# Asking for one weight chunk ahead of the index-key stores, and counting single events on shared semaphores

## The diff under test

SyncE issues the two loads of chunk 4 (`C_Q1`) ahead of the store of tile 1 of the index keys, where before it issued them at tile 0 of chunk 3, behind the stores of tiles 0, 1 and 2. The other chunks keep their places. Twelve events that occur once each are counted on three semaphores, one for each engine that signals them (`s_dve_once`, `s_pe_once`, and `s_zero` with one more count), where ten semaphores held them before; a wait names the count at which its event has come.

```diff
+    s_dve_once = sem("dve_once")
+    VECTORS_READY, SOFTPLUS_SUM, HEAD_WEIGHTS_SPREAD, HEAD_WEIGHTS_PLACED, SMP_SCORES, MASKS_READY = 1, 2, 3, 4, 5, 6
+    s_pe_once = sem("pe_once")
+    VECTORS_TURNED, WEIGHT_COLUMN, STATES_TURNED = 1, 2, 3
+    SMP_WEIGHTS_CLEARED, ZEROS_READY, ROUTER_CLEARED = 1, 2, 3
...
             for gi, (c, t) in enumerate(SEQ):
                 name, c0, w = CHUNKS[c]
-                if t == 0 and C_Q0 <= c < NCH - 2:
+                if (c, t) == (C_KW, 1):
+                    load_chunk(C_Q1)
+                if t == 0 and C_Q1 <= c < NCH - 2:
                     load_chunk(c + 1)
...
-            sp.wait_ge(s_zero, 1)
+            sp.wait_ge(s_zero, ZEROS_READY)
...
-            g.memset(WQ[:, :, :], 0.0).then_inc(s_setup, 1)
+            g.memset(WQ[:, :, :], 0.0).then_inc(s_zero, 1)
...
                 if gi == POS[C_K0, 0]:
-                    pe.wait_ge(s_smp_scores, 1)
+                    pe.wait_ge(s_dve_once, SMP_SCORES)
...
-            pe.wait_ge(s_masks_ready, 1)
+            pe.wait_ge(s_dve_once, MASKS_READY)
...
-            act.wait_ge(s_states_turned, 1)
+            act.wait_ge(s_pe_once, STATES_TURNED)
```

More of the change, by code:

```diff
@@ L306, in build @@
     s_smp_values_added = sem("smp_values_added")
-    s_masks_ready = sem("masks_ready")
     s_smp_dots = sem("smp_dots")
@@ L312, in build @@
     s_dots = sem("dots")
-    s_weight_column = sem("weight_column")
     s_smp_p_turned = sem("smp_p_turned")
@@ L318, in build @@
     s_smp_logits = sem("smp_logits")
-    s_smp_scores = sem("smp_scores")
     s_dve_own = sem("dve_own")
@@ L341, in build @@
     s_w_out_products = sem("w_out_products")
-    s_states_turned = sem("states_turned")
     s_attn_normed = sem("attn_normed")
@@ L370, in build @@
     s_block_products = sem("block_products")
-    s_setup = sem("setup")
     s_softplus_act = sem("softplus_act")
-    s_softplus_dve = sem("softplus_dve")
+    s_dve_once = sem("dve_once")
[3 more added lines that the diff above has]
+    SMP_WEIGHTS_CLEARED, ZEROS_READY, ROUTER_CLEARED = 1, 2, 3
     s_std_ready = sem("std_ready")
@@ L377, in build @@
     s_values_loaded = [sem(f"values_loaded_{i}") for i in range(2)]
-    s_vectors_ready = sem("vectors_ready")
     s_v_stored = sem("v_stored")
-    s_vectors_turned = sem("vectors_turned")
-    s_head_weights_placed = sem("head_weights_placed")
     s_chunk_lo = sem("chunk_lo")
@@ L805, in _ @@
             sp.dma_start(TABS[:, :], I["c_before"][:, 128:]).then_inc(s_lnp, 16)
-            sp.wait_ge(s_zero, 2)
+            sp.wait_ge(s_zero, ROUTER_CLEARED)
             with nc.allow_non_contiguous_dma(reason="router weights have short rows"):
@@ L1010, in turn_vectors @@
                     last = tr(PS[:, 6, NV * k:NV * k + NV], VIN[0:NV, 128 * k:128 * k + 128], IDENT[0:NV, 0:NV])
-                last.then_inc(s_vectors_turned, 1)
+                last.then_inc(s_pe_once, 1)
             def transpose_group(gi):
@@ L1024, in kw_products @@
                 if cc == 0:
-                    pe.wait_ge(s_vectors_ready, 1)
+                    pe.wait_ge(s_dve_once, VECTORS_READY)
                     pe.wait_ge(s_chunk_lo, 2 * (C_KW + 1))
@@ L1051, in sample_index_step @@
                 if i == 1:
-                    pe.wait_ge(s_head_weights_placed, 1)
-                    mm(PS[:, 4, 0:BATCH_S], QSEL[:, :], OFB, start=True, stop=True).then_inc(s_weight_column, 1)
+                    pe.wait_ge(s_dve_once, HEAD_WEIGHTS_SPREAD)
+                    mm(PS[:, 4, 0:BATCH_S], QSEL[:, :], OFB, start=True, stop=True).then_inc(s_pe_once, 1)
                 if i < BATCH_S:
@@ L1063, in sample_index_step @@
                         pe.wait_ge(s_z_T_stored, turned(POS[C_Q1, TT - 1]))
-                        pe.wait_ge(s_head_weights_placed, 2)
+                        pe.wait_ge(s_dve_once, HEAD_WEIGHTS_PLACED)
                     pe.wait_ge(s_smp_relu, b_ + 1)
@@ L1296, in _ @@
                 last = tr(PS[0:36, 6 + k // 4, 128 * (k % 4):128 * (k % 4) + 128], OUTC[:, k, :], IDENT)
-            last.then_inc(s_states_turned, 1)
+            last.then_inc(s_pe_once, 1)
             def turn_x1(t):
@@ L1493, in softplus @@
             def softplus():
-                act.wait_ge(s_vectors_ready, 1)
+                act.wait_ge(s_dve_once, VECTORS_READY)
                 lam = VEC[:, :, 7]
@@ L1498, in softplus @@
                 a_(VTMP[:, 1, :], VTMP[:, 0, :], ACT.Exp, scale=-1.0).then_inc(s_softplus_act, 1)
-                act.wait_ge(s_softplus_dve, 1)
+                act.wait_ge(s_dve_once, SOFTPLUS_SUM)
                 a_(VTMP[:, 7, :], VTMP[:, 2, :], ACT.Ln).then_inc(s_softplus_act, 1)
@@ L1854, in _ @@
             low_chunk(1)
-            dve.wait_ge(s_vectors_turned, 1)
-            v.tensor_copy(VEC[:, :, :], PS[:, 6, 0:KB * NV].rearrange("p (k n) -> p k n", k=KB)).then_inc(s_vectors_ready, 1)
-            dve.wait_ge(s_vectors_ready, 1)
+            dve.wait_ge(s_pe_once, VECTORS_TURNED)
+            v.tensor_copy(VEC[:, :, :], PS[:, 6, 0:KB * NV].rearrange("p (k n) -> p k n", k=KB)).then_inc(s_dve_once, 1)
+            dve.wait_ge(s_dve_once, VECTORS_READY)
             v.tensor_scalar(HB[:, :, :], VEC[:, :, 5:7], 0.5, None, ALU.mult)
@@ L1860, in _ @@
             dve.wait_ge(s_softplus_act, 1)
-            v.tensor_scalar(T_(2), T_(1), 1.0, None, ALU.add).then_inc(s_softplus_dve, 1)
-            dve.wait_ge(s_softplus_dve, 1)
+            v.tensor_scalar(T_(2), T_(1), 1.0, None, ALU.add).then_inc(s_dve_once, 1)
+            dve.wait_ge(s_dve_once, SOFTPLUS_SUM)
             link(v.tensor_scalar(T_(3), T_(2), 1.0, None, ALU.subtract))
@@ L1919, in _ @@
             v.tensor_tensor(QSEL[:, :].rearrange("p (h q) -> p h q", h=H), SAMEQ.rearrange("p (h q) -> p h q", h=H),
-                            WI[:, TP, :].unsqueeze(2).broadcast_to([128, H, SEQ_S]), ALU.mult).then_inc(s_head_weights_placed, 1)
-            dve.wait_ge(s_weight_column, 1)
+                            WI[:, TP, :].unsqueeze(2).broadcast_to([128, H, SEQ_S]), ALU.mult).then_inc(s_dve_once, 1)
+            dve.wait_ge(s_pe_once, WEIGHT_COLUMN)
             link(v.tensor_copy(WCOL[:, :], PS[:, 4, 0:BATCH_S]))
-            dve.wait_ge(s_setup, 1)
+            dve.wait_ge(s_zero, SMP_WEIGHTS_CLEARED)
             for b_ in range(BATCH_S):
@@ L1926, in _ @@
                 last = v.tensor_scalar(WQ[:, b_, cs], SAMEQ[:, 0:SEQ_S], WCOL[:, b_:b_ + 1], None, ALU.mult)
-            last.then_inc(s_head_weights_placed, 1)
+            last.then_inc(s_dve_once, 1)
             ob = OFB.unsqueeze(2).broadcast_to([128, BATCH_S, SEQ_S])
@@ L1935, in _ @@
             link(v.tensor_tensor(SC[:, so + 512:so + LK], PS[:, 3, 0:128], OWN[:, 0, :], ALU.mult))
-            v.tensor_tensor(SC[:, so + 512:so + LK], SC[:, so + 512:so + LK], OWN[:, 1, :], ALU.add).then_inc(s_smp_scores, 1)
-            dve.wait_ge(s_smp_scores, 1)
+            v.tensor_tensor(SC[:, so + 512:so + LK], SC[:, so + 512:so + LK], OWN[:, 1, :], ALU.add).then_inc(s_dve_once, 1)
+            dve.wait_ge(s_dve_once, SMP_SCORES)
             v.memset(QDB[:, :, :, :], 0.0).then_inc(s_smp_q_cleared, 1)
@@ L1981, in _ @@
                 last = v.tensor_scalar(RBM[:, b_, :], SAMEQ, OFB[:, b_:b_ + 1], None, ALU.mult)
-            last.then_inc(s_masks_ready, 1)
+            last.then_inc(s_dve_once, 1)
             for j in range(NPAIR + 3):
```

## What the kernel has to compute

```python
z = x @ w_in
q, k, v, qi, ki, wi, xr, gr, ga, gb = jnp.split(z, SPLIT_POINTS, axis=-1)
q = rope(q.reshape(B, S, N_HEADS, HEAD_DIM), pos)
k = rope(k.reshape(B, S, N_HEADS, HEAD_DIM), pos)
...
ki = rope(ki[:, :, None, :], pos)[:, :, 0, :]
...
dots = jnp.einsum('bqhd,bsd->bqhs', qi, ki) * (IDX_DIM ** -0.5)
score = jnp.einsum('bqhs,bqh->bqs', jax.nn.relu(dots), wi)
...                                  # top-256 keys by score, attention over them
...                                  # RG-LRU branch, merge, w_out, LayerNorm1
...                                  # grouped mixture of experts, LayerNorm2
```

## Baseline

| what | value |
|---|---|
| time, median of 3 (lowest to highest) | 1589.61 us (1586.62 to 1592.03) |
| the profiled execution: its time, its span | 1591.06 us, 1589.2 us |
| TensorE matmuls busy | 1492.0 us, 94% |
| TensorE weight loads busy | 1342.3 us, 84% |
| VectorE / ScalarE / GpSimd busy | 874.2 / 530.8 / 466.1 us |
| chain that ended last: PE, DVE, DMA, ACT | 88%, 5%, 3%, 2% |
| mean granted clock of TensorE | 0.972 |

### Its profile

The page is one execution under the profiler, slowest core; times in us unless marked ns, Lnnn a source line. Parts: engine busy times, 40 slices in busy tenths (PEclk is TensorE's granted clock), DMA queues, the critical chain, the costliest instruction groups (busy, mean ns, idle before and its releaser), DMA issues.

```text
span 1589.2 us, 24858 instructions
## 1 busy us (share of the span) xinstructions
PE 1492.0 (94%) x10079; PEld 1342.3 (84%) x10086; DVE 874.2 (55%) x1550; ACT 530.8 (33%) x960; POOL 466.1 (29%) x479
## 2 busy tenths in 40 slices
PE   8989999999998999999999999999999699999980
PEld 7976579999998566789989989999999589889870
DVE  3237819999998677531546545545237433333335
ACT  4235532211112555520465465302002132222225
POOL 3745425713232000013334334332110123334220
PEclk9999999999999799999999999999999699999995
DMA  5111011223322000953111111225406689999946
GB/s 195 42 34 41 14 47 54 72 77 102 96 85 78 1 28 21 328 166 95 38 47 37 37 47 34 70 91 194 125 1 228 229 226 261 279 279 261 268 100 249
DMA packets 124802, 185.91 MB, mean 117 GB/s; under 512 B 14664, under 2 KB 77516, under 8 KB 124696
## 3 DMA queue, kind: packets, MB, share of 16 engines
q1 hardware_dynamic: 117528, 159.28, 30.7%
q0 software_dynamic: 7168, 25.17, 8.0%
HBM read 143.48 MB, written 40.95 MB: 116 GB/s over the span
## 4 chain that ended last, share of the span: by engine, by line
PE 88%; DVE 5%; DMA 3%; ACT 2%; issue 1%; SPq 0%; POOL 0%; POOLq 0%; DVEq 0%; ACTq 0%
PE psum L565 20%; PE psum L566 19%; PE psum L567 19%; PE psum L1383 10%; PE psum L1180 3%; PE psum L1170 2%; PE psum L1202 2%; PE psum L1043 2%; PE psum L1151 2%; PE psum L1375 1%; DMA w_gate_up<-in_w_gate_up 1%; PE psum L1318 1%; PE psum L1020 1%; DVE y L2256 1%; PE psum L1215 1%
## 5 line engine op out<-in xcount | busy, mean ns | idle before, releaser
L565 PE MATMUL psum<-x_hi,ring_hi 128*128 128x384 f32 x768 | 259.0, 337 | 0.5 <-ACT v L1591 0.5
L567 PE MATMUL psum<-x_lo,ring_hi 128*128 128x384 f32 x768 | 256.6, 334 | 0.0
L566 PE MATMUL psum<-x_hi,ring_lo 128*128 128x384 f32 x768 | 256.5, 334 | 0.0
L925 POOL CAST ring_hi<-ring_raw 128x512 fp32r<-128x512 f32 x88 | 66.0, 750 | 577.8 <-PE psum L567 412.4
L565 PE MATMUL psum<-w_hi,x_hi 128*128 128x256 f32 x576 | 172.7, 300 | 4.3 <-ACT z L1599 4.0
L1383 PE MATMUL psum<-expert_rows_T,w_gate_up 128*128 128x192 f32 x1024 | 170.9, 328 | 1.6 <-DMA w_gate_up<-in_w_gate_up 1.0
L1383 PEld LDWEIGHTS psum<-expert_rows_T,w_gate_up 128*128 128x128 f32 x1024 | 168.5, 191 | 3.9 <-issue 2.2
L566 PE MATMUL psum<-w_hi,x_lo 128*128 128x256 f32 x576 | 163.8, 284 | 0.0
L567 PE MATMUL psum<-w_lo,x_hi 128*128 128x256 f32 x576 | 163.6, 284 | 0.0
L565 PEld LDWEIGHTS psum<-x_hi,ring_hi 128*128 128x128 f32 x768 | 144.2, 188 | 1.7 <-ACT v L1591 0.7
L566 PEld LDWEIGHTS psum<-x_hi,ring_lo 128*128 128x128 f32 x768 | 144.2, 188 | 1.1
(11 more groups left out here) (333 smaller groups left out, 3070.4 us busy)
## 6 DMA issues: line engine op xcount, KB each, us to landing
w_gate_up<-in_w_gate_up SPq DMA_DIRECT2D x16, 2048.0 KB, 14.0
ring_raw<-in_w_in SPq DMA_DIRECT2D x64, 256.0 KB, 3.5
w_down<-in_w_down SPq DMA_DIRECT2D x16, 1024.0 KB, 8.9
w_raw<-in_w_in SPq DMA_DIRECT2D x16, 512.0 KB, 4.7
k_cache<-in_cache_k SPq DMA_DIRECT2D x8, 1024.0 KB, 5.8
v_cache<-in_cache_v SPq DMA_DIRECT2D x8, 1024.0 KB, 7.0
gate_sigmoid<-sigmoid_out SPq DMA_DIRECT2D x14, 576.0 KB, 3.2
sigmoid_in<-gate_sigmoid SPq DMA_DIRECT2D x8, 576.0 KB, 3.8
```

The lines of the kernel that those rows point to most:

```text
L565: nc.tensor.matmul(out, ah, bh, start=first, stop=False)
L566: nc.tensor.matmul(out, al, bh, start=False, stop=False)
L567: return nc.tensor.matmul(out, ah, bl, start=False, stop=last)
L925: link(g.tensor_copy(RHI[:, p_ % 2, :, :], RRAW[:, p_ % 2, :, :]))
```

## On the chip

Change in run time: -0.41%.

| | time, median (lowest to highest) | against before, ratio with 95% interval |
|---|---|---|
| before | 1589.68 us (1586.62 to 1592.03, 6 runs) | |
| with the change | 1583.82 us (1580.18 to 1585.17, 6 runs) | 0.9959 [0.9943, 0.9975] |

0.41% of 1589.7 us is 6.5 us, with an interval of 4.0 to 9.1 us. The profiled executions took 1591.06 us before and 1585.06 us after, with spans of 1589.2 and 1583.2 us: 6.0 us apart. The kernel became faster by a little, and the interval does not reach zero.

The account below looks back on a forecast made before the run. The prediction took TensorE to bound the kernel where the change acts. Its terms summed as 1589.6 - 4.0 - 1.7 + 0.9 = 1584.8 us, with a range of 1581.8 to 1588.6 us.

Parts of the forecast that it names:

- The 4.0 us wait goes: TensorE's single stop, until ScalarE copies tile 0 of chunk 3 out of PSUM, was to vanish: 4.0 us gained.
- The low clock behind the wait, 1.7 us, goes: Behind TensorE's pause, 5 us at a granted clock of 0.66 were to return to full clock: about 1.7 us gained.
- 0.9 us come back through the key stores: VectorE's index-key rotation, sharing one buffer, was to wait more for stores without TensorE's pause as slack: 0.9 us lost.
- The merged semaphores give nothing: Counts raised by one engine in order, nothing waiting for a later event than before: no time gained or lost.
- Everything behind moves forward whole: All work behind the stretch follows TensorE, so the rest was to shift forward by the full gain, to 1584.8 us.
- The way to the other side: Stores held behind loads delay the rotation at several tiles; two 3.2 us waits, also dropping the clock, end near 1591 us.
- The chances: Whole kernel: faster by over 0.3% 0.45, within 0.3% 0.46, slower by over 0.3% 0.09.

## Afterwards

### Why the prediction was right

**The main cause.** SyncE issued the load of chunk 4's first half behind three index-key stores, at 91.78 us. ScalarE, which splits that half into its high part ahead of copying tile 0 of chunk 3 out of PSUM, waited 5.09 us for it. TensorE needed the copy and stood still for 4.0 us. With the load issued at 84.13 us that wait is 0.2 us. The stretch around it, from ScalarE's split of the second half of chunk 3 to its first `relu_dots`, took 34.56 us instead of 40.21, and 34.73 us with only the loads moved and the semaphores left alone. With the load left late and only ScalarE's split moved behind the copy, the wait is 0.2 us too, and the stretch took 35.38 us. Both ends of the chain are shown: the load's place and ScalarE's order.

**The 4.0 us wait goes.** The forecast took 4.0 us off for it. Right. From the split of chunk 3's second half to the copy of tile 0 took 96.68 - 85.75 = 10.93 us before and 93.08 - 85.98 = 7.10 us after, 3.83 us less. The Trainium skill, "TensorE: Matmul & The Clock Gate", section "Architectural detail: the array is 16× 32×32, not 1× 128×128", says that ScalarE and VectorE take their work strictly first in, first out. The traces agree: with the split ahead of the copy in the program, the copy came after it in each of them, 0.96 us behind the split's start in the three in which that split awaited the load (96.68 - 95.72 before, the same with only the semaphores merged, and 94.03 - 93.07 with the load one store later).

**The low clock behind the wait, 1.7 us, goes.** Right in kind, a little large. The 1.7 us were 5 us at a granted clock of 0.66, as 5 x 0.34. Before, from 97.57 to 100.77 us, 15 matmuls of 128x256 started 0.21 us apart, which is the lower level of 1.2 GHz; after, they start 0.12 us apart, at 2.4 GHz, so the spacing does not quite halve, and 15 x 0.09 is 1.4 us. Two rows of TensorE's timeline in the kernel before, and then two in the one after:

```profile
98.21 0.41 PE L565 MATMUL psum<-w_hi,x_hi 128*128 128x256 f32 x1
98.42 0.41 PE L566 MATMUL psum<-w_hi,x_lo 128*128 128x256 f32 x1
```

```profile
98.31 0.28 PE L561 MATMUL psum<-w_hi,x_hi 128*128 128x256 f32 x1
98.43 0.28 PE L562 MATMUL psum<-w_hi,x_lo 128*128 128x256 f32 x1
```

ScalarE's copies of tiles 0 and 1 before, and that of tile 1 after:

```profile
96.68 0.37 ACT L1599 ACTIVATE z<-psum 128x256 f32<-128x256 f32 x1
...
101.77 0.38 ACT L1599 ACTIVATE z<-psum 128x256 f32<-128x256 f32 x1 [4.20 <-PE psum L567]
```

```profile
96.69 0.38 ACT L1597 ACTIVATE z<-psum 128x256 f32<-128x256 f32 x1 [2.70 <-PE psum L563]
```

From the copy of tile 0 to that of tile 1 took 101.77 - 96.68 = 5.09 us before and 96.69 - 93.08 = 3.61 us after: 1.48 us. With the load issued one store later than in the change, and the pause so cut to 1.4 us, this interval was 3.60 us (97.63 - 94.03) and the clock 1.00. The Trainium skill, in the same page, section "What's actually happening", has the clock halve after an idle stretch; by that rule the longer pause pays twice. The traces agree for 4.0 us of idling, and a pause of 1.4 us did not do it.

**0.9 us come back through the key stores.** This step failed. It said that the rotation of index keys would wait more for its stores once TensorE's pause no longer gave it slack. VectorE's waits from 90 to 118 us, before and then after:

```profile
DVE rope_tmp_index_key L1892 <- DMA out_new_k_idx_prompt<-roped: 6.3, 3, 3.2
```

```profile
DVE rope_tmp_index_key L1890 <- DMA out_new_k_idx_prompt<-roped: 3.2, 2, 1.6
```

They fell by 3.1 us, and TensorE's 1.5 us wait for a rotated index key vanished. The forecast had not counted that wait at all: it took the 4.0 us to be the only stop of TensorE there. With the load one store later, VectorE waited 9.0 us for stores in that window and TensorE still waited for no index key, so what VectorE waits is not what TensorE pays.

The 1.5 us wait had a late rotation and a collision behind it. Before, the store issued at 104.81 us took 3.0 us to land, where most took 1.4 or 1.5 us, and the next rotation began 1.97 us behind the copy that it needed (107.95 - 105.98), where the one before had begun 0.27 us behind its own. With only the semaphores merged it was 3.2 us at the same tile. After the change the one slow store (3.2 us) was that issued at 89.10 us, and TensorE did not wait for it. Why the store at 104.81 us landed late stays open. The collision is this: VectorE's last step of one rotation took 2.35 us, where the same step took 0.29 us one tile earlier, and it ran in the very time in which GpSimd wrote a low part. The 2.06 us more that it took cover the 1.5 us that TensorE waited. VectorE's and GpSimd's timeline in the kernel before:

```profile
108.67 0.29 DVE L1896 TENSOR_TENSOR roped<-z,rope_tmp_index_key 128x128 f32<-128x128 f32 x1
...
111.95 2.35 DVE L1896 TENSOR_TENSOR roped<-z,rope_tmp_index_key 128x128 f32<-128x128 f32 x1
```

```profile
111.79 2.35 POOL L890 TENSOR_TENSOR w_lo<-w_raw,w_hi 128x1024 fp32r<-128x1024 f32 x1
```

The Trainium skill, "SBUF — State Buffer", section "Who interferes with whom", says that a VectorE `tensor_tensor` with both inputs in SBUF contends with GpSimd's reads, that the port pair which the two share is an exclusive lock, and that the order of issue decides which of them blocks. The rows agree: VectorE's step began second, at 111.95 us against 111.79, and ended at 114.30 us, just behind GpSimd's at 114.14 us. After the change the same step took at most 0.85 us.

What did come back came from another engine. GpSimd needs about 2.4 us to rotate a tile and about 2.4 us for the low part of half a chunk, 4.8 us together, and at full clock a tile takes TensorE 3.6 us. So in the two tiles with a low part GpSimd's rotation is late. Before, tile 0's pause and the slow tile behind it hid the first such tile. After the change, GpSimd and then TensorE:

```profile
95.95 2.39 POOL L888 TENSOR_TENSOR w_lo<-w_raw,w_hi 128x1024 fp32r<-128x1024 f32 x1
98.30 0.74 POOL L912 TENSOR_TENSOR roped<-z,rope 128x256 f32<-128x256 f32 x1
...
99.96 0.73 POOL L917 TENSOR_TENSOR roped<-roped,rope_tmp 128x256 f32<-128x256 f32 x1
```

```profile
100.74 0.44 PE L1018 MATMUL psum<-misc,roped 128*128 128x128 f32 x2 [0.47 <-POOL roped L917]
```

TensorE's wait names GpSimd's rotation, 0.47 us. From copy to copy this gave back 0.48 us at tile 2 (4.09 us instead of 3.61), and at tile 5 the vanished 1.5 us wait and the new 0.6 us one left 0.81 us of gain (4.17 us instead of 4.98). The term thus was a gain of 0.33 us and not a loss of 0.9. The sum of the stretch: 3.83 + 1.48 - 0.48 + 0.81 = 5.64 us, measured 5.65. Against the forecast's 4.8 us the failed term makes 1.23 us more, and the first two terms, 5.31 us instead of 5.7, make 0.39 us less. That the time came within 1.0 us of the forecast (1583.82 against 1584.8) is in part luck: two errors went opposite ways, and the whole time is known to some 2.5 us only.

The 2.35 us step stands in both traces that have the 4.0 us pause (before, and with only the semaphores merged) and in none of the four others. That it vanished through the moved rhythm alone is argued from the rows; no run moved GpSimd's low part by itself.

**The merged semaphores give nothing.** Right, within about 2 us by the whole time: with the semaphores merged and the loads left in place the ratio was 0.9999, the two waits stood as before, and the stretch took 40.21 us in both traces.

**Everything behind moves forward whole.** Right within what can be seen: 5.65 us in the stretch, 6.5 us in the whole time, from 4.0 to 9.1 us. With only the loads moved, the stretch lost 5.48 us and the whole time 4.6 us, from 2.1 to 7.1 us. A loss or gain of 1 or 2 us behind the stretch could not be seen, as that part varies by 5 us from trace to trace.

**The way to the other side**, about 1591 us, was that stores held behind the loads and landing late would delay the rotation at several tiles. It did not come: the second key tile's store went out at 89.10 us, when the tile had only just been rotated (88.78 + 0.29 = 89.07 us). It did land late, after 3.2 us, but no other store there took over 1.8 us.

**The chances** put a gain of over 0.3% (0.45) and a change within 0.3% (0.46) about level, as the forecast gain lay on that bound. It measured 0.41%, with an interval from 0.25% to 0.57%, which still holds the bound.

### What to carry to other kernels

When a wait of the busiest engine names another engine, ask what that engine was doing just before: here ScalarE's copy was called late, and the cause was a transfer awaited one instruction ahead of it. Either the transfer is issued earlier or the instruction that awaits it is moved behind the one that others need; both cured it here, with 5.48 and 4.83 us off the stretch. A pause of several microseconds on TensorE is priced with the slow matmuls behind it (3.83 + 1.48 us here), and a shift between two engines' rhythms can hide or make a collision, so the small waits around the stretch are to be read again after every such change.

### What the runs showed of the hardware

- A 4.0 us pause of TensorE was followed by matmuls at half clock, 1.48 us dearer over the next tile; pauses of 1.4 and 1.5 us in the same stage were followed by a clock of 1.00.
- A VectorE addition of 128x128 elements with both inputs in SBUF took 0.29 us alone and 2.35 us while GpSimd ran a 2.35 us operation on SBUF operands; with only the semaphores merged it was again 2.35 us, beside 2.36 us on GpSimd.
- Most stores of one index-key tile landed 1.4 or 1.5 us after they were issued, but one took 3.0 us in the kernel before, 3.2 us with the change, 3.2 us with only the semaphores merged, 3.0 us with only the loads moved and 4.0 us with the load one store later. Why is open.
- Merging ten semaphores into three moved neither the stretch (40.21 us in both traces) nor the time (0.9999, interval 0.9987 to 1.0011).
